# Expert put-back on 128 rows with stacked parts, and another order of primary and overflow passes

**Profiler page.** How to read it: one execution, slowest core, us unless ns; L and a number is a source line. 1 busy time by engine, 2 the same in 40 slices (tenths; PEclk the granted TensorE clock), 3 DMA queues, 4 the chain that set the end, 5 groups by cost and what they waited for, 6 DMA issues and landing times.

```text
span 1122.5 us, 29448 instructions
## 1 busy us (share of the span) xinstructions
PE 1055.0 (94%) x12292; PEld 681.3 (61%) x12292; DVE 537.4 (48%) x1127; ACT 400.1 (36%) x767; POOL 71.7 (6%) x115
## 2 busy tenths in 40 slices
PE   4799988999999999999996999899999999999993
PEld 2689887555555555555544999655555555555541
DVE  0443757544444434444338886664444444344436
ACT  0473424233333333322324553423333333333321
POOL 1120120010000000011110202001000000000000
PEclk9799989999999999999997999999999999999997
DMA  9996885799999996244465758799999999500000
GB/s 328 368 342 229 314 310 197 276 399 408 408 408 408 408 408 266 99 155 164 153 205 173 191 167 295 276 365 393 409 408 408 409 407 408 201 2 2 2 2 38
DMA packets 107179, 303.33 MB, mean 270 GB/s; under 512 B 9868, under 2 KB 41116, under 8 KB 107048
## 3 DMA queue, kind: packets, MB, share of 16 engines
q1 hardware_dynamic: 93136, 261.12, 60.9%
q0 software_dynamic: 11536, 37.36, 9.8%
q10 hardware_dynamic: 2376, 2.97, 0.8%
HBM read 500.15 MB, written 2.60 MB: 448 GB/s over the span
## 4 chain that ended last, share of the span: by engine, by line
PE 85%; DVE 8%; DMA 3%; ACT 2%; issue 1%; SPq 1%; POOL 0%; DVEq 0%; ACTq 0%
PE ps L1773 82%; PE ps L1776 3%; DMA slab<-in_w_mod 2%; DVE small L1395 1%; DVE temp L1393 1%; DVE temp L1390 1%; SPq L671 1%; DVE slab L1204 1%; DMA feat_raw<-fold_rows 1%; DVE lo_main L1147 0%; DVE x_lo L1473 0%; DMA fold_rows<-mod_row 0%; DVE x_tok L1421 0%; DVE small L1226 0%; DVE temp L1419 0%
## 5 line engine op out<-in xcount | busy, mean ns | idle before, releaser
L1773 PE MATMUL ps<-slab 128*32 128x256 f32 (+2 forms) x7792 | 542.6, 422 | 0.7 <-ACT slab L961 0.7
L1773 PEld LDWEIGHTS ps<-slab 128*32 128x32 f32 (+1 forms) x7792 | 259.0, 111 | 264.9 <-issue 143.1
L1635 DVE SCALAR_TENSOR_TENSOR o_lo<-ps,ex,o_hi 128x512 fp32r<-128x512 f32 x192 | 143.5, 751 | 174.7 <-ACT o_hi L1070 170.4
L1070 ACT ACTIVATE o_hi<-ps,ex 128x512 fp32r<-128x512 f32 x192 | 131.7, 687 | 192.9 <-PE ps L1773 182.4
L1060 ACT ACTIVATE slab<-ps 128x128 f32<-128x128 f32 x96 | 26.6, 277 | 268.5 <-PE ps L1773 268.5
L1616 DVE TENSOR_TENSOR ex<-slab,ps 128x128 f32<-128x128 f32 x96 | 27.6, 288 | 189.9 <-ACT slab L1060 189.9
L1773 PE MATMUL ps<-pick_at,x_hi 128*128 128x256 f32 x384 | 106.3, 309 | 0.8 <-DVE slab L1510 0.7
L1147 DVE TENSOR_TENSOR lo_main<-slab,hi_main 128x2048 fp32r<-128x2048 f32 x30 | 68.7, 2290 | 66.8 <-ACT hi_main L857 66.6
L1773 PEld LDWEIGHTS ps<-pick_at,x_hi 128*128 128x128 f32 x384 | 72.3, 188 | 39.6 <-issue 36.8
L1773 PE MATMUL ps<-pick_at,x_lo 128*128 128x256 f32 x384 | 95.5, 282 | 0.0
L1773 PE MATMUL ps<-o_hi,put_at 64*128 64x512 f32 x384 | 87.6, 451 | 5.4 <-DVE o_lo L1635 5.4
(11 more groups left out here) (251 smaller groups left out, 986.6 us busy)
## 6 DMA issues: line engine op xcount, KB each, us to landing
slab<-in_exp_w_gate SPq DMA_DIRECT2D x256, 512.0 KB
slab<-in_exp_w_up SPq DMA_DIRECT2D x256, 512.0 KB
slab<-in_exp_w_down SPq DMA_DIRECT2D x256, 512.0 KB
slab<-in_w_mod SPq DMA_DIRECT2D x22, 1024.0 KB, 12.2
slab<-in_w_in_even SPq DMA_DIRECT2D x11, 1024.0 KB, 10.4
slab<-in_w_mod POOLq DMA_DIRECT2D x10, 1024.0 KB, 7.3
slab<-in_w_in_odd SPq DMA_DIRECT2D x10, 1024.0 KB, 7.1
temp<-in_w_mod POOLq DMA_DIRECT2D x8, 1024.0 KB, 5.6
```

Of the source, the lines that this page charges most:

```text
L1070: nc.scalar.activation(o_hi[:, c * 512:(c + 1) * 512], ps[:, 6 + c, :], ACT.Copy, scale=slot_gate[:, j % 2:j % 2 + 1]).then_inc(o_hi_out, 1)
L1635: V.scalar_tensor_tensor(out=o_lo[:, cols], in0=ps[:, 6 + c, :], scalar=slot_gate[:, j % 2:j % 2 + 1], in1=o_hi[:, cols].bitcast(F32), op0 ...
L1773: return nc.tensor.matmul(out, w, x, start=start, stop=stop)
```

**Starting point.**

- median of three executions: 1125.13 us
- profiled execution, time / span: 1124.65 us / 1122.5 us
- TensorE busy: 1055.0 us (94%)
- VectorE busy: 537.4 us (48%)
- ScalarE busy: 400.1 us (36%)
- chain that ended last, TensorE's share: 85%
- rounded part, 128x512, ScalarE, mean: 687 ns
- rest, 128x512, VectorE, mean: 751 ns
- put-back matmul, rounded part / rest, mean: 451 / 392 ns
- DMA in most primary passes: 408 GB/s
- DMA in the last overflow passes of layer 1: 2 GB/s

**Reference program.**

```python
def moe_ffn(h, router_w, router_b, wg, wu, wd, sg, su, sd):
    x = h.reshape(-1, shp[-1])
    scores = jax.nn.sigmoid((x @ router_w).astype(jnp.float32))
    ...
    gate = jnp.einsum('tk,tke->te', w, jax.nn.one_hot(eidx, N_EXPERTS, dtype=jnp.float32)).astype(x.dtype)
    hg = jnp.einsum('td,edf->tef', x, wg)
    hu = jnp.einsum('td,edf->tef', x, wu)
    y = jnp.einsum('tef,efd->td', jax.nn.silu(hg) * hu * gate[:, :, None], wd)
    y = y + (jax.nn.silu(x @ sg) * (x @ su)) @ sd
    return y.reshape(shp)
```

**Patch.** Two things are changed. The put-back matmuls contract over 128 rows: for each group, the 64 rows of the rounded part and the 64 rows of the rest are stacked in one tile (`o_put`), the rest being written to the other half of the partitions, and the transposed 0/1 matrix is written once for each half. Four matmuls of 128 rows stand where eight of 64 rows stood, and the split and the 0/1 matrix are made in steps of 64 rows. And in each layer 16 primary passes come first, then a primary and an overflow pass in turn; ranks and gates are laid out in that order, the gates are spread to slots pass by pass, and the 0/1 matrices of a block are made earlier.

```diff
--- before.py
+++ after.py
@@ -57,7 +57,8 @@
 
 def sequence():
 
-    return [("p", i) for i in range(PRIMARY)] + [("o", i) for i in range(OVER)]
+    first = PRIMARY - OVER
+    return [("p", i) for i in range(first)] + [(kind, i + first * (kind == "p")) for i in range(OVER) for kind in ("p", "o")]
 
 
 SEQ = sequence()
@@ -361,13 +362,12 @@
 
         x_slots = part(HI_AT, 2 * KC * BLOCK * P).rearrange("p (s k a n) -> p s k a n", s=2, k=KC, a=BLOCK)
         x_rows = [x[:, :, :].rearrange("p k t -> p (k t)").rearrange("p (g k f) -> p g k f", g=G, k=KC) for x in (x_hi, x_lo)]
-        o_hi = placed("o_hi", FEAT_AT, [P, D])
-        o_lo = placed("o_lo", FEAT_AT + D, [P, D])
+        o_put = placed("o_put", FEAT_AT, [P, G, D])
         bias_rows = mod_row[0:6 * DEPTH, :]
         next_raw = [T(4096, 2, D), pf[:, 3 * D:5 * D].rearrange("p (k n) -> p k n", k=2), next_third[:, :, :]]
         pick_at = placed("pick_at", PROJ_AT + 5 * D, [P, 2, BLOCK, G, 2, CAP])
         pick_gate = pf[:, 6 * D:6 * D + 512].rearrange("p (a n) -> p a n", a=BLOCK)
-        put_at = placed("put_at", PROJ_AT + 6 * D + 512, [P, 2, P])
+        put_at = sb("put_at", [P, 2, G, P], F32R)
         slot_silu = pf[:, 6 * D + 768:6 * D + 896]
         slot_ht = pf[:, 6 * D + 896:7 * D]
 
@@ -414,6 +414,10 @@
         first, beyond, rank_from = X(1125, 1), X(1126, 1), X(1127, 1)
         slot_gate = X(1128, 2)
         turned_pick = X(256, 128)
+
+        def slots_of(g):
+
+            return slice(2 * CAP * g, 2 * CAP * (g + 1))
 
         def whole(x):
             return x.rearrange("p (k n) -> p k n", k=2)
@@ -1065,10 +1069,12 @@
                     act.wait_ge(put_out, done - 1)
                     nc.scalar.activation(turned_pick, ps[:, bank, TOK + P:TOK + 2 * P], ACT.Copy).then_inc(slot_t_out, 1)
                     act.wait_ge(put_out, done)
-                    for c in range(2):
-                        act.wait_ge(down_mm, 2 * (done - 1) + c + 1)
-                        nc.scalar.activation(o_hi[:, c * 512:(c + 1) * 512], ps[:, 6 + c, :], ACT.Copy,
-                                             scale=slot_gate[:, j % 2:j % 2 + 1]).then_inc(o_hi_out, 1)
+                    for g in range(G):
+                        for c in range(2):
+                            act.wait_ge(down_mm, 2 * (done - 1) + c + 1)
+                            own = slots_of(g)
+                            nc.scalar.activation(o_put[own, g, c * 512:(c + 1) * 512], ps[own, 6 + c, :], ACT.Copy,
+                                                 scale=slot_gate[own, j % 2:j % 2 + 1]).then_inc(o_hi_out, 1)
 
             split_to(in_unit(0, 0))
             for l in range(DEPTH):
@@ -1473,16 +1479,24 @@
                     V.tensor_tensor(out, ps[:, b, :].rearrange("p (k f) -> p k f", k=4), hi.bitcast(F32), ALU.subtract) \
                         .then_inc(rows_lo, 1)
 
+            def late_cols(cols, kind):
+
+                return cols[:, :, EXPERTS - 2 * OVER:].rearrange("p g (i w u) -> p g i w u", w=2, u=2)[:, :, :, kind, :]
+
             def primaries(cols, of):
 
                 of3 = of.rearrange("p (g e) -> p g e", g=G)
-                link(V.tensor_copy(cols[:, :, 0:EXPERTS], of3))
+                early = EXPERTS - 2 * OVER
+                V.tensor_copy(cols[:, :, 0:early], of3[:, :, 0:early])
+                link(V.tensor_copy(late_cols(cols, 0), of3[:, :, early:].rearrange("p g (i u) -> p g i u", u=2)))
 
             def picks(l, block):
 
                 n = l * BLOCKS + block
                 if block > 0:
-                    dve.wait_ge(slot_t, l * ARRAYS + (block - 1) * BLOCK)
+                    dve.wait_ge(slot_t, l * ARRAYS + max(block - 2, 0) * BLOCK)
+                if block > 1:
+                    dve.wait_ge(gates_ready, l * ARRAYS + (block - 1) * BLOCK)
                 cols = slice(2 * BLOCK * block, 2 * BLOCK * (block + 1))
                 for g in range(G):
                     of = rank_cols[:, g, cols].rearrange("p (a u) -> p a u", u=2)
@@ -1492,17 +1506,15 @@
                 ins.then_inc(picks_ready, 1)
                 dve.wait_ge(picks_ready, n + 1)
 
-            def pick_gates(l, block):
-
-                if block > 0:
-                    dve.wait_ge(slot_t, l * ARRAYS + block * BLOCK)
-                cols = slice(2 * BLOCK * block, 2 * BLOCK * (block + 1))
-                to4 = pick_gate.rearrange("p a (g u n) -> p a g u n", g=G, u=2)
-                for g in range(G):
-                    of = gate_cols[:, g, cols].rearrange("p (a u) -> p a u", u=2)
-                    ins = V.tensor_tensor(to4[:, :, g], pick_at[:, block % 2, :, g].bitcast(F32),
-                                          of.unsqueeze(3).broadcast_to([P, BLOCK, 2, CAP]), ALU.mult)
-                ins.then_inc(gates_ready, 1)
+            def pick_gates(l, j):
+
+                if j >= BLOCK:
+                    dve.wait_ge(slot_t, l * ARRAYS + j - BLOCK + 1)
+                block, a = j // BLOCK, j % BLOCK
+                V.tensor_tensor(pick_gate[:, a].rearrange("p (g u n) -> p g u n", g=G, u=2),
+                                pick_at[:, block % 2, a].bitcast(F32),
+                                gate_cols[:, :, 2 * j:2 * j + 2].unsqueeze(3).broadcast_to([P, G, 2, CAP]),
+                                ALU.mult).then_inc(gates_ready, 1)
 
             def slots_from(l, block, c):
 
@@ -1538,8 +1550,9 @@
                         .then_inc(over_out, 1)
                 else:
                     of, og = (ps[:, bank, 64 * x:64 * x + 64].rearrange("p (g n) -> p g n", g=G) for x in range(2))
-                    V.tensor_tensor(rank_cols[:, :, EXPERTS:], of, K("job_rank").rearrange("p (g n) -> p g n", g=G), ALU.subtract)
-                    V.tensor_copy(gate_cols[:, :, EXPERTS:], og)
+                    V.tensor_tensor(late_cols(rank_cols, 1), of.rearrange("p g (i u) -> p g i u", u=2),
+                                    K("job_rank").rearrange("p (g i u) -> p g i u", g=G, u=2), ALU.subtract)
+                    V.tensor_copy(late_cols(gate_cols, 1), og.rearrange("p g (i u) -> p g i u", u=2))
                     number = ps[:, bank, 128:192]
                     link(V.tensor_scalar(job_b, number, 0.0, DEPTH * EXPERTS + 1.0, ALU.is_equal, ALU.mult))
                     V.scalar_tensor_tensor(out=job_rows[:, :], in0=number, scalar=l * EXPERTS - 1.0, in1=job_b,
@@ -1558,7 +1571,7 @@
                 else:
                     V.tensor_tensor(rows, rows, src, ALU.add).then_inc(next_out, 1)
 
-            def next_section_out(j, bank):
+            def next_section_out(j):
 
                 i = NEXT_FOLD[j]
                 raw = trip_in(4 + i)
@@ -1608,17 +1621,22 @@
                 for j in range(ARRAYS):
                     done = l * ARRAYS + j + 1
                     block, a, bank = j // BLOCK, j % BLOCK, slot_bank(j)
-                    if a == 0:
-                        pick_gates(l, block)
-                        if block + 1 < BLOCKS:
-                            picks(l, block + 1)
+                    if j == 0:
+                        pick_gates(l, 0)
+                        picks(l, 1)
                     dve.wait_ge(silu_out, done)
                     V.tensor_tensor(slot_h, slot_silu, ps[:, bank, HID:2 * HID], ALU.mult).then_inc(h_ready, 1)
                     if block + 1 < BLOCKS:
                         slots_from(l, block + 1, 2 * a + 1)
                     dve.wait_ge(slot_t_out, 2 * done)
-                    V.tensor_scalar(put_at[:, j % 2, :], turned_pick, 0.0, None, ALU.not_equal)
+                    for g in range(G):
+                        for rows in range(2):
+                            V.tensor_scalar(put_at[slots_of(rows), j % 2, g, :], turned_pick[slots_of(g)], 0.0, None, ALU.not_equal)
                     V.tensor_reduce(slot_gate[:, j % 2:j % 2 + 1], turned_pick, AX.X, ALU.max).then_inc(put_out, 1)
+                    if j + 1 < ARRAYS:
+                        pick_gates(l, j + 1)
+                    if a == 2 and block + 2 < BLOCKS:
+                        picks(l, block + 2)
                     if j < 2:
                         norm_tokens(l, 0, j)
                     if j < 3:
@@ -1627,13 +1645,15 @@
                         late_section_out(l)
                     if l + 1 < DEPTH and next_group(j) is not None:
                         next_rows(j, bank)
-                    if l + 1 < DEPTH and j in NEXT_FOLD:
-                        next_section_out(j, bank)
-                    for c in range(2):
-                        dve.wait_ge(o_hi_out, 2 * (done - 1) + c + 1)
-                        cols = slice(c * 512, (c + 1) * 512)
-                        V.scalar_tensor_tensor(out=o_lo[:, cols], in0=ps[:, 6 + c, :], scalar=slot_gate[:, j % 2:j % 2 + 1],
-                                               in1=o_hi[:, cols].bitcast(F32), op0=ALU.mult, op1=ALU.subtract).then_inc(o_lo_out, 1)
+                    if l + 1 < DEPTH and j in NEXT_FOLD and j + 1 < ARRAYS:
```

(22 more changed lines are left out.)

**After the run.** New time over old: 0.9926, so faster.

| | before | after |
|---|---|---|
| median (executions) | 1125.32 us (4) | 1117.38 us (4) |
| range | 1124.81 to 1126.75 us | 1116.18 to 1117.89 us |
| profiled execution's span | 1122.5 us | 1114.4 us |

The ratio is 0.9926, with a 95% interval of 0.9909 to 0.9943: the change makes the kernel 0.74% faster. A second set of runs on another occasion gave 1117.32 us and 0.9932 (0.9919 to 0.9946).

The account below looks back on a forecast made before the run. The prediction took TensorE in the expert passes as the bound. About 10.5 us gained, against 3 us lost at layer ends and perhaps 1 us in first passes, led from 1125.32 us to likeliest 1118 us, range 1107 to 1130.

Parts of the forecast that it names:

- main cause: Put-back in expert passes: on 128 rows the tile-shape change after the transposes goes away, saving 0.10 to 0.15 us per pass.
- the four full-height matmuls stream as long as four pairs of 64 rows did: Put-back on TensorE: the two 64-row matmuls of a pair already run side by side, so streaming time stays the same.
- 0.10 to 0.15 us saved per pass: Put-back in each pass: saving from one tile-shape change fewer, at about 0.10 us a change.
- 88 x 0.12 = 10.5 us: Total gain: 88 of 96 passes save 0.12 us each; the last four of a layer wait for copies.
- the split in four steps instead of two is hidden in a plain pass: ScalarE and VectorE split: a result is whole some 1.5 us later, but still before the gather needs its bank.
- 0.3 us of slack: Plain pass: result comes about 5.0 us after the down projection starts, the gather needs its bank 5.3 us after.
- the way to a slower kernel: Gathers: without the slack each waits some 0.3 us, giving 1140 us; chance of slower 0.20.
- 88 x 0.2 = 18 us: Slower case: loss net of gains over 88 passes if each gather waits, ending at 1140 us.
- 1 us lost in the first passes: First passes, where VectorE also normalises tokens and finds overflow jobs: perhaps 1 us more lost.
- 2 x 1.5 us lost at the ends of the layers: End of each layer: the later split result is not hidden there, 3 us lost in all.
- the pass order is worth nothing: Primary and overflow passes in turn: halves weight traffic per pass but gives about nothing, since both kinds take 7.81 us.

**Why the prediction was right.**

The forecast of 1118 us (1107 to 1130) met the measured 1117.38 us. Its main cause was right, most of its other terms were mis-sized, and one part of the diff was overlooked. The errors nearly cancelled, so that the number came so close is partly luck.

- **The main cause: put-back matmuls of 128 rows need no change of tile shape behind the transposes, which have 128 rows too.** This was forecast and holds. A plain pass, one without extra work, fell from 7.80 to 7.61 us, 13.83 us over 73 such passes. With the put-back alone taken back to 64 rows and all else kept, a pass was 7.80 us and the kernel 1133.3 us instead of 1117.4 us. With half of the columns on 64 rows and half on 128, so one change of shape more still, a pass was 8.00 us and the kernel 1150.7 us. That the four full-height matmuls stream as long as four pairs of 64 rows did, as forecast, is seen too: 1.11 us from the first of them to the next tile kind, against 1.13 us.
- **Mis-sized: 0.10 to 0.15 us saved per pass.** It is 0.19 us. The forecast read the cost of a change off the first and the last pair of the put-back, which take 0.33 us each where one in the middle takes 0.235. That time is still there: it is part of the 1.11 us. What went is a gap ahead of the put-back, which the rows of the forecast did not show, 0.20 us between the start of the last transpose and the first pair, now 0.03 us. In all, the passes from the fifth of each layer on, four disturbed ones aside, took 15.25 us less, where 88 x 0.12 = 10.5 us was forecast. The Trainium skill says in "TensorEngine Tiling (Array Packing)", section "Key Properties", that a change of tiling mode drains the engine; the runs agree, with 0.19 to 0.20 us a change.
- **Right: the split in four steps instead of two is hidden in a plain pass.** The forecast gave it 0.3 us of slack; in the trace of the kernel after, the rest parts are done 0.39 us before the gather starts, and 0.97 us before its second half, which is what needs the last of them. The added work of ScalarE and VectorE (+119.9 and +213.2 us busy) cost nothing in the plain passes, all of which run at 7.60 to 7.61 us. So the way to a slower kernel, each gather waiting for the split, did not open. Its price was added up wrongly: 88 x 0.2 = 18 us on top of 1125 us is 1143 us, not the forecast's 1140.
- **Mis-sized: 1 us lost in the first passes.** It was 4.46 us in passes 1 to 3 of both layers. There VectorE has the token norm and the overflow jobs to do as well, is busy without a break for longer than a pass, and TensorE waits for the rest parts, 2.7 us in layer 0, 1.36 us of it in one place. With the old pass order alone put back these passes took the same 53.6 us, so the order has no part in it. What the split, the 0/1 matrix in four steps and the gates spread pass by pass each cost there, no run separates.
- **Right and wrong: 2 x 1.5 us lost at the ends of the layers.** At the end of layer 1 it was 1.54 us. At the end of layer 0 the stretch became 3.56 us shorter: the diff also moves the last fold of modulation rows, a step of VectorE, out of the last pass, where VectorE had waited 5.0 us for a DMA before the last rest parts. With the fold alone put back the kernel took 1122.1 us, so the move is worth 4.7 us, and the stretch was 2.4 us longer than before the change (151.2 against 148.87 us, in an execution 6 us above the median): by that execution a loss like the one forecast is there, hidden by the move. The forecast did not see the move in the diff, although it is larger than every loss that it counted.
- **About right: the pass order is worth nothing.** With the old order alone put back the kernel took 1115.0 and 1115.3 us, some 2 us less than with the new one, a difference whose intervals overlap. This nil is a sum. The new order spares 2.1 to 3.0 us of waits for weights, which a faster pass would meet at 408 to 409 GB/s. And it loses 4.8 to 5.5 us in four passes, nearly all of it in three of them, where modulation rows make trips of 8 KB through memory: the median trip lands after 6.0 us instead of 2.6, VectorE waits 9.9 us for the trips, and TensorE 3.7 us for VectorE. Both parts were missing from the forecast. In "DMA: Bandwidth & Descriptors", section "Bandwidth", the Trainium skill has 425 GB/s measured for a transfer of 16 MB issued from GpSimd; here, with loads of 512 KB issued from SyncE, the rate stayed at 408 to 409 GB/s while TensorE waited.

By runs that each undo one part, then: 128 rows are worth 15.9 us, the moved fold 4.7 us, the order about -2 us. Against this stand some 6 us of losses in the first passes and at the end of layer 1, which the traces put down to the rest parts coming later (no run undid the split alone).

**What to carry to other kernels.**

When a TensorE stream is full, count its changes of tile shape and read the gap ahead of each, not only the matmuls: here one change, 0.2 us in a pass of 7.8 us, decided the result, and the added work of other engines cost nothing where a plain pass had slack, here 0.4 to 1.0 us. Then look at the passes that are not plain, the first, the last and those with extra work, since what the slack hides in 73 passes is paid in full there. A wait for a DMA round trip should not stand on the engine that has to deliver the next result, and such a trip took longer here beside more traffic (6.0 to 6.2 us at 351 to 362 GB/s, 2.1 to 2.7 us at less than 30 GB/s).

**What the runs showed of the hardware.**

- A change of TensorE's tile shape (128x128, 64x128 and 128x32 tiles in turn) costs 0.19 to 0.20 us at a granted clock of 1.00, and such changes add up: 7.61, 7.80 and 8.00 us for a pass with none, one and two more. Between the transposes and the put-back, the first weights of a new shape were loaded 0.20 us after the last transpose had started, and at once where the shape stayed.
- ScalarE and VectorE took as long for 64 partitions as for 128: 679 against 687 ns, and 749 against 751 ns, with VectorE writing to the other half of the partitions.
- An 8 KB transfer issued from GpSimd landed after 6.0 to 6.2 us at 351 to 362 GB/s of traffic, and after 2.1 to 2.7 us at less than 30 GB/s (seven transfers, with either pass order).
